# The next stage's first weight units on two token blocks, between the LayerNorms of the last two; LayerNorm sums by accumulators

## The diff under test

The first three units of the stages "v", "pw1" and "up" are computed on the two blocks normalised first, between the transposes of the third and fourth block (`turns_end`, `ahead`), and on the other two blocks at the start of the stage (`up_columns`). Two of these units have slots of their own (`f_hi`, `f_lo`), which share memory with attention's `prob` and `diff`; so the convolution's diagonal matrices, which lie there too, are built later, by ScalarE in place of GpSimd. LayerNorm's row sum is accumulated by the residual add, and the squares by ScalarE with an accumulator; the centred block goes to the buffer `gate`. The low part of the block before is subtracted ahead of the last step of a LayerNorm rather than behind it.

```diff
+AHEAD = 2
+AHEAD_STAGES = ("v", "pw1", "up")
...
+def ahead_place(u):
+
+    for n, start in enumerate(ahead_starts()):
+        if start <= u < start + AHEAD:
+            return n, u - start
+    return None
+
+
+def ring_number(u):
+
+    return u - AHEAD * sum(start <= u for start in ahead_starts())
...
+def first_half(b):
+
+    return slice(2 * P, SEQ) if order_of(b - 1) == ORDER else slice(0, 2 * P)
+
+
+def second_half(b):
+
+    return slice(0, 2 * P) if order_of(b - 1) == ORDER else slice(2 * P, SEQ)
...
+    prob = sb("prob", [P, 2, 2, SEQ])
+    diff = sb("diff", [P, 2, SEQ])
+    diffT = sb("diffT", [P, 2, SEQ])
+    f_hi = nc.alloc_sbuf_tensor_at("f_hi", [P, AHEAD, UNIT], f32r, offset=shared0)
+    f_lo = nc.alloc_sbuf_tensor_at("f_lo", [P, AHEAD, UNIT], f32r, offset=shared0 + AHEAD * UNIT * 4)
...
-        def diagonals(c):
-
-            n0 = sum(PE_TAPS[:c])
-            for k in range(PE_TAPS[c]):
-                n = n0 + k
-                if n >= DIAGS:
-                    pool.wait_ge(diag_used, n - DIAGS + 1)
-                at = col["dw_w", 0] + c * CONV_W + k
-                nc.gpsimd.tensor_scalar(diag[:, n % DIAGS, :], ident, cols[:, at:at + 1], 1.0,
-                                        ALU.mult, ALU.mult).then_inc(diag_done, 1)
...
+            def squares(s):
+
+                t = order_of(b - 1)[s]
+                act.wait_ge(mean_ready, TB * (b - 1) + s + 1)
+                nc.scalar.activation(ps[:, 2 * t:2 * t + 2, :], x_nat[:, t, :].rearrange("p (b n) -> p b n", b=2), ACT.Square,
+                                     bias=neg_mean[:, s % 2:s % 2 + 1], accum_out=sq_sum[:, s % 2:s % 2 + 1]).then_inc(sq_done, 1)
...
             if to_pooling(b):
                 act.wait_ge(a_lo_done, chunks_before(i, "down") + FC)
+            else:
+                if b % 2 and MIXER[i % 3] == "pooling":
+                    act.wait_ge(pw_done, 1)
+                for k in range(AHEAD):
+                    split_w(next_unit(i, half) + k)
+            squares(0)
             for s in range(TB):
+                if s < TB - 1:
+                    squares(s + 1)
                 if s == TB - 1 and not to_pooling(b):
-                    for k in range(LEAD):
-                        split_w(next_unit(i, half) + k)
+                    split_w(next_unit(i, half) + AHEAD)
                 transposed(b, s)
...
+                def diagonal(n):
+
+                    if n >= DIAGS:
+                        act.wait_ge(diag_used, n - DIAGS + 1)
+                    nc.scalar.activation(diag[:, n % DIAGS, :], ident, ACT.Copy,
+                                         scale=cols[:, tap_at[n]:tap_at[n] + 1]).then_inc(diag_done, 1)
...
-        def normalise(i, half, s, last_unit):
+        def normalise(i, half, s, last_unit, onward):
 
             n = 2 * i + half
             t = order_of(n)[s]
@@ -673,21 +750,24 @@
             xs, y = x_nat[:, t, :], ps[:, 2 * t:2 * t + 2, :].rearrange("p b n -> p (b n)")
             if mixer == "convolution":
                 dve.wait_ge(resid_ready, s + 1)
-                link(nc.vector.tensor_tensor(xs, xs, y, ALU.add))
-            else:
-                link(nc.vector.scalar_tensor_tensor(xs, xs, ALPHA, y, ALU.mult, ALU.add))
-            for h in range(2):
-                st = nc.vector.bn_stats(stats[:, s % 2, h, :], x_nat[:, t, h * BANK:(h + 1) * BANK])
-            link(st)
-            link(nc.vector.bn_aggr(mean_var[:, s % 2, :], stats[:, s % 2, :, :].rearrange("p h n -> p (h n)")))
-            nc.vector.tensor_scalar(var_eps[:, s % 2:s % 2 + 1], mean_var[:, s % 2, 1:2], EPS, None, ALU.add).then_inc(var_ready, 1)
+            part = slice(s % 2, s % 2 + 1)
+            link(nc.vector.scalar_tensor_tensor(xs, xs, 1.0 if mixer == "convolution" else ALPHA, y, ALU.mult, ALU.add,
+                                                accum_out=row_sum[:, part]))
+            nc.vector.tensor_scalar(neg_mean[:, part], row_sum[:, part], -1.0 / D, None, ALU.mult).then_inc(mean_ready, 1)
+            dve.wait_ge(mean_ready, TB * n + s + 1)
             if s == 0:
                 dve.wait_ge(ln_loaded, 32 * (n + 1))
                 if to_pooling(n + 1):
                     dve.wait_ge(bias_folded, 1)
-            link(nc.vector.scalar_tensor_tensor(xs, xs, mean_var[:, s % 2, 0:1], ln_gb[:, 0, :], ALU.subtract, ALU.mult))
+            centred = gate[:, :, :].rearrange("p b n -> p (b n)")
+            nc.vector.scalar_tensor_tensor(centred, xs, neg_mean[:, part], ln_gb[:, 0, :], ALU.add, ALU.mult).then_inc(ln_centred, 1)
+            dve.wait_ge(sq_done, TB * n + s + 1)
+            nc.vector.tensor_scalar(var_eps[:, part], sq_sum[:, part], 1.0 / D, EPS, ALU.mult, ALU.add).then_inc(var_ready, 1)
+            if s and onward:
+                transposed(n + 1, s - 1)
+            dve.wait_ge(ln_centred, TB * n + s + 1)
             dve.wait_ge(rstd_ready, TB * n + s + 1)
-            nc.vector.scalar_tensor_tensor(xs, xs, rstd[:, s % 2:s % 2 + 1], ln_gb[:, 1, :], ALU.mult, ALU.add).then_inc(x_new, 1)
+            nc.vector.scalar_tensor_tensor(xs, centred, rstd[:, part], ln_gb[:, 1, :], ALU.mult, ALU.add).then_inc(x_new, 1)
...
+            from_pooling = b % 2 and MIXER[i % 3] == "pooling"
+
+            def split_ahead():
+                for k in range(AHEAD):
+                    split_w(next_unit(i, half) + k)
+
+            if onward and not from_pooling:
+                split_ahead()
             for s in range(TB):
-                normalise(i, half, s, last_unit)
-                if s and onward:
-                    transposed(b, s - 1)
+                if s == TB - 1 and from_pooling:
+                    split_ahead()
+                normalise(i, half, s, last_unit, onward)
             if onward:
-                for k in range(LEAD):
-                    split_w(next_unit(i, half) + k)
+                split_w(next_unit(i, half) + AHEAD)
                 transposed(b, TB - 1)
...
+        def up_columns(u, bank, at):
+
+            split_ready(u)
+            for k in range(KD):
+                w = [x[:, k * P:(k + 1) * P] for x in (weight_hi(u), weight_lo(u))]
+                m = exact(ps[:, bank, at], w, (xT_hi[:, k, at], xT_lo[:, k, at]), k == 0, k == KD - 1)
+            return m
+
         def up(i, stage, n):
-            u0, g0 = unit0[i, stage], gated_before(i, stage)
+            u0, g0, bank = unit0[i, stage], gated_before(i, stage), up_bank(i, stage)
+            b = 2 * i + (stage == "up")
 
             def pair(c, it=None):
                 if g0 + c >= 2:
 
                     pe.wait_ge(gated, (0 if it is None else it * 2) + (g0 + c - 1))
                 for s in range(2):
-                    up_unit(u0 + 2 * c + s, 2 * (c % 2) + s, it)
-
-            pair(0)
-            pair(1)
-            with pe.Fori(0, n // 2 - 1) as it:
-                pair(2, it)
-                pair(3, it)
+                    up_unit(u0 + 2 * c + s, bank + 2 * (c % 2) + s, it)
+
+            turned(b)
+            for k in range(AHEAD + 1):
+                up_columns(u0 + k, bank + k, second_half(b)).then_inc(w_used, 1)
+            up_unit(u0 + AHEAD + 1, bank + AHEAD + 1)
+            if stage == "up":
+                with pe.Fori(0, n // 2 - 1) as it:
+                    pair(2, it)
+                    pair(3, it)
+            else:
+                for c in range(2, n):
+                    pair(c)
...
+        def ahead(b, k):
+
+            if k == 0:
+                pe.wait_ge(xT_hi_done, turned_before(b) + 2)
+                pe.wait_ge(xT_lo_done, turned_before(b) + 2)
+            i, stage = b // 2, "up" if b % 2 else UNITS[MIXER[b // 2 % 3]][0][0]
+            u0 = unit0[i, stage]
+            if stage == "v":
+                split_ready(u0 + k)
+                for t in order_of(b - 1)[:2]:
+                    v_block(u0, k, t)
+            else:
+                up_columns(u0 + k, up_bank(i, stage) + k, first_half(b))
+
+        def turns_end(b):
+
+            ahead(b, 0)
+            turn(b, 2)
+            ahead(b, 1)
+            turn(b, 3)
+            ahead(b, 2)
...
-                elif s and b < 2 * DEPTH:
+                elif s in (1, 2) and b < 2 * DEPTH:
                     turn(b, s - 1)
             if b < 2 * DEPTH and not to_pooling(b):
-                turn(b, TB - 1)
-                turned(b)
+                turns_end(b)
...
-                for c in range(KD):
-                    split_ready(unit0[i, "v"] + c)
+                v0 = unit0[i, "v"]
+                turned(2 * i)
+                for c in range(AHEAD + 1):
+                    for t in order_of(2 * i - 1)[2:]:
+                        m = v_block(v0, c, t)
+                    m.then_inc(w_used, 1)
+                for c in range(AHEAD + 1, KD):
+                    split_ready(v0 + c)
                     for t in ORDER:
-                        m = down_block((xT_hi[:, c, :], xT_lo[:, c, :]), unit0[i, "v"] + c, t, c == 0, c == KD - 1)
```

(137 more changed lines are left out.)

15 lines of the change are left out of this document (8 added, 7 removed).

## The program it belongs to

```python
for i in range(DEPTH):
    mixer, j = i % N_MIXERS, i // N_MIXERS
    if mixer == 0:
        h = _diff_attention(x, ...)
    elif mixer == 1:
        h = _conformer_conv(x, ...)
    else:
        h = _multiscale_pool(x, ...)
    x = _layer_norm(ALPHA * x + h, ln1_g[i], ln1_b[i])
    x = _layer_norm(ALPHA * x + _swiglu(x, ffn_w13[i], ffn_w2[i]), ln2_g[i], ln2_b[i])
...
def _layer_norm(x, g, b):
    mu = jnp.mean(x32, axis=-1, keepdims=True)
    var = jnp.mean(jnp.square(x32 - mu), axis=-1, keepdims=True)
    y = (x32 - mu) * lax.rsqrt(var + LN_EPS) * g + b
```

## Where the time went without the edit

| | |
|---|---|
| time, median of 3 runs | 2528.84 us (2527.17 to 2531.03) |
| profiled execution, its own time | 2529.83 us |
| its span | 2527.9 us |
| TensorE matmul, busy | 2290.3 us (91%) |
| TensorE weight load, busy (overlaps) | 1858.2 us (74%) |
| VectorE, busy | 1125.8 us (45%) |
| ScalarE, busy | 658.8 us (26%) |
| GpSimd, busy | 167.3 us (7%) |
| chain that ended last: TensorE, issue, VectorE | 61%, 25%, 12% |
| of it VectorE's convolution taps, L858 | 5% |
| TensorE waits for x_nat, L690, before transposes | 45.4 us in 12 waits |

### Profiler output for the unedited kernel

The page is one execution under the profiler, slowest core; times in us unless marked ns, Lnnn a source line. Parts: engine busy times, 40 slices in busy tenths (PEclk is TensorE's granted clock), DMA queues, the critical chain, the costliest instruction groups (busy, mean ns, idle before and its releaser), DMA issues.

```text
span 2527.9 us, 28695 instructions
## 1 busy us (share of the span) xinstructions
PE 2290.3 (91%) x10496; PEld 1858.2 (74%) x10496; DVE 1125.8 (45%) x1530; ACT 658.8 (26%) x995; POOL 167.3 (7%) x168
## 2 busy tenths in 40 slices
PE   6888679999989888999999799999888767999998
PEld 5655467888877787888888688888665546788886
DVE  2366463223357996222335522233535645322335
ACT  2233322222322102222221222232223332222221
POOL 0000010000014231100001000000000001000000
PEclk9899789999999999999999899999889978999999
DMA  5111014333224102433321233332211101433231
GB/s 176 51 34 42 17 51 116 100 100 93 99 60 131 60 18 68 141 100 94 97 99 59 84 100 97 91 103 91 92 51 34 42 17 50 117 100 99 86 105 58
DMA packets 256385, 203.40 MB, mean 80 GB/s; under 512 B 6224, under 2 KB 235600, under 8 KB 256320
## 3 DMA queue, kind: packets, MB, share of 16 engines
q1 hardware_dynamic: 252688, 189.49, 24.8%
q0 software_dynamic: 3632, 13.02, 1.7%
HBM read 200.39 MB, written 2.10 MB: 80 GB/s over the span
## 4 chain that ended last, share of the span: by engine, by line
PE 61%; issue 25%; DVE 12%; POOL 2%; ACT 0%; POOLq 0%; DVEq 0%; ACTq 0%
PE ps L959 20%; PE ps L960 20%; PE ps L961 20%; DVE hid L858 5%; POOL rstd L391 2%; DVE stats L680 1%; DVE w_lo L632 1%; DVE x_nat L690 1%; DVE x_nat L678 1%; DVE xT_lo L698 1%; PE ps L1296 1%; PE ps L1026 0%; DVE mean_var L682 0%; PE ps L1249 0%; DVE hid L854 0%
## 5 line engine op out<-in xcount | busy, mean ns | idle before, releaser
L959 PE MATMUL ps<-xT_hi,w_hi 128*128 128x512 f32 x1792 | 719.2, 401 | 21.1 <-DVE xT_lo L698 13.1
L960 PE MATMUL ps<-xT_lo,w_hi 128*128 128x512 f32 x1792 | 710.8, 397 | 0.0
L961 PE MATMUL ps<-xT_hi,w_lo 128*128 128x512 f32 x1792 | 709.2, 396 | 0.0
L632 DVE TENSOR_TENSOR w_lo<-raw,w_hi 128x1024 fp32r<-128x1024 f32 x352 | 425.2, 1233 | 375.4 <-ACT w_hi L405 374.9
L405 ACT ACTIVATE w_hi<-raw 128x1024 fp32r<-128x1024 f32 x352 | 369.8, 1057 | 714.9 <-PE ps L961 712.1
L959 PEld LDWEIGHTS ps<-xT_hi,w_hi 128*128 128x128 f32 x1792 | 345.6, 193 | 95.3 <-issue 15.7
L961 PEld LDWEIGHTS ps<-xT_hi,w_lo 128*128 128x128 f32 x1792 | 344.7, 192 | 73.8
L960 PEld LDWEIGHTS ps<-xT_lo,w_hi 128*128 128x128 f32 x1792 | 345.7, 193 | 70.8
L946 DVE TENSOR_TENSOR hid<-gate,ps 128x512 f32 x88 | 60.5, 687 | 709.7 <-PE ps L961 709.7
L959 PE MATMUL ps<-w_hi,a_hi 128*128 128x512 f32 x832 | 327.0, 393 | 10.8 <-ACT a_hi L408 10.8
L960 PE MATMUL ps<-w_lo,a_hi 128*128 128x512 f32 x832 | 325.2, 391 | 0.0
(11 more groups left out here) (114 smaller groups left out, 1708.2 us busy)
## 6 DMA issues: line engine op xcount, KB each, us to landing
raw<-in_w SPq DMA_DIRECT2D x264, 512.0 KB, 4.0
raw<-in_wqkv SPq DMA_DIRECT2D x48, 512.0 KB, 3.8
raw<-in_pw SPq DMA_DIRECT2D x24, 512.0 KB, 4.4
raw<-in_wo SPq DMA_DIRECT2D x16, 512.0 KB, 3.5
ln_gb<-in_g POOLq DMA_DIRECT2D x8, 512.0 KB, 4.1
ln_gb<-in_b POOLq DMA_DIRECT2D x8, 512.0 KB, 5.6
x_nat<-in_x SPq DMA_DIRECT2D x4, 512.0 KB, 6.3
out<-x_nat SPq DMA_DIRECT2D x4, 512.0 KB, 2.6
```

The lines of the kernel that those rows point to most:

```text
L632: nc.vector.tensor_tensor(w_lo[:, r, :], raw[:, r, :], w_hi[:, r, :].bitcast(f32), ALU.subtract).then_inc(w_lo_done, 1)
L959: nc.tensor.matmul(dst, lhs[0], rhs[0], start=start, stop=False, skip_group_check=check)
L960: nc.tensor.matmul(dst, lhs[0], rhs[1], start=False, stop=False, skip_group_check=check)
L961: return nc.tensor.matmul(dst, lhs[1], rhs[0], start=False, stop=stop, skip_group_check=check)
```

## A guess before measuring

TensorE was taken to set the end, idle and then at half clock at stage boundaries. 70 us less 8, about 6 and some 7, plus 3 at the start, gave 52 us saved: 2477 us, 2455 to 2502 in 8 cases of 10.

## Measured

New time over old: 0.9748, so faster.

The changed kernel takes 2465.87 us (median of 4 runs, 2465.04 to 2466.82) against 2529.94 us (median of 4 runs) for the kernel before: ratio 0.9748, 95% interval 0.9731 to 0.9765, so 64.1 us less. The profiled execution's span fell from 2527.9 to 2463.4 us, by 64.5 us.

The account below looks back on a forecast made before the run.

Parts of the forecast that it names:

- the worth of the early units at a boundary: At six of seven inner boundaries, early units fill 8.5 us idle and recover some 3 us of clock: 11.6 us each.
- remaining waits: At the six boundaries with early work, about 1 us of TensorE waiting stays at each, 6 us in all.
- second weight loads hide: At five boundaries with 256-column halves, loads stay hidden: 144 halves cost 17.4 us against 15.8, 1.6 us more.
- feared case: Second weight loads do not hide: 87 us added at five boundaries against 62 saved, about 2554 us; slower by over 0.2%: 0.06.
- the LayerNorm itself hardly gets shorter: In LayerNorm, bn_stats leaves VectorE, but centring, once parallel to GpSimd's 1.49 us power, now precedes it; low-part subtraction fits that wait.
- the last boundary: At the kernel's end, with no stage behind it, the changed LayerNorm gives about nothing.
- the convolution's term: At the convolution, VectorE's taps bound the stage anyway; with the place after pooling, some 7 us comes off the saving.
- the boundary behind pooling: After pooling, 11.6 us less a deduction for late weight splits, part of some 7 us shared with the convolution.
- The sum: Whole kernel: 70 us, less 8, 6 and some 7, with perhaps 3 at the start, gives 52 us saved.
- The start: At the kernel's start the change may give 3 us.

## Looking back

### Why the prediction was right in the main and wrong in three terms

**The main cause of the measured outcome** is that TensorE's wait for the last block's LayerNorm is filled with work of the next stage. At the five inner boundaries away from pooling the wait ahead of the last transposes fell from 5.9 us to between 0.69 and 0.83 us, the wait of 2.61 us behind them is gone, and the granted clock, 0.50 after these waits, stayed at 1.00. Three numbers show it: with the early units (the next stage's first three weight units, on the two blocks that are ready) and the old LayerNorm the kernel took 59.0 us less than before; with the new LayerNorm alone, 15.3 us less, and the wait was still 5.27 us; and with the last two blocks' transposes put ahead of the early units, and nothing else different from the changed kernel, it took 27.7 us more than that kernel. The 59.0 us hold about 9.5 us that came with the move of the convolution's diagonals, below; the early units were not run without that move.

**Right: the worth of the early units at a boundary.** The forecast was 8.5 us idle and 3 us of clock, 11.6 us each, less about 1 of remaining waits and, where weights are loaded twice, 1.6: 9.0 us, and 10.6 into attention, whose early units load no weights twice. With the early units and the old LayerNorm the four boundaries that lie neither ahead of the convolution nor next to pooling gave 9.42, 8.44 and 9.84 us and, into attention, 11.53. With the whole change they gave 11.04, 11.65, 11.44 and 13.30 us; the difference is the LayerNorm's, below.

**Right: second weight loads hide.** The feared case was that a half matmul does not hide its own weight load: 0.11 us of matmul plus 0.12 us of load. The trace has 0.120 us for a 256-column matmul with its own load, so 144 halves take 17.3 us; the forecast had 17.4. The Trainium skill's page "TensorE: Matmul & The Clock Gate", section "The mechanism", lists that weight loads overlap with matmuls in flight only when the row group differs. The paragraph above that list in the same section of the Trainium skill's page also has a load pulled ahead when it targets the background weight buffer. Here every load fills all 128 rows; by the row groups alone an estimate from the section "LDWEIGHTS (loading the stationary operand)" of that page of the Trainium skill would be 0.107 us of load on top of each matmul. The measured pace of 0.120 us does not agree with that, and the measurement decides; whether the background buffer is the reason, no run here shows.

**Wrong: "the LayerNorm itself hardly gets shorter".** The forecast kept GpSimd's power at 1.49 us and only moved the centring ahead of it, so the last boundary, with nothing behind it, was to give nothing. It gave 2.39 us, and on top of the early units the new LayerNorm gave 1.6 to 3.2 us in each of the five stretches between two LayerNorms away from pooling. Timeline of the last block, kernel before, then changed:

```profile
2518.91 1.21 DVE L678 SCALAR_TENSOR_TENSOR x_nat<-x_nat,ps 128x1024 f32<-128x1024 f32 x1
...
2521.80 1.28 DVE L688 SCALAR_TENSOR_TENSOR x_nat<-x_nat,mean_var,ln_gb 128x1024 f32<-128x1024 f32 x1
2521.96 1.52 POOL L391 TENSOR_TENSOR rstd<-var_eps,neg_half 128x1 f32<-128x1 f32 x1 [4.35 <-DVE var_eps L683]
2523.58 1.28 DVE L690 SCALAR_TENSOR_TENSOR x_nat<-x_nat,rstd,ln_gb 128x1024 f32<-128x1024 f32 x1 [0.51 <-POOL rstd L391]
```

```profile
2455.49 1.22 DVE L754 SCALAR_TENSOR_TENSOR x_nat<-x_nat,ps 128x1024 f32<-128x1024 f32 x1 [0.54 <-PE ps L1052]
...
2456.94 1.28 DVE L763 SCALAR_TENSOR_TENSOR gate<-x_nat,neg_mean,ln_gb 128x1024 f32<-128x1024 f32 x1
...
2458.45 0.55 POOL L439 TENSOR_TENSOR rstd<-var_eps,neg_half 128x1 f32<-128x1 f32 x1 [4.89 <-DVE var_eps L765]
2459.10 1.28 DVE L770 SCALAR_TENSOR_TENSOR x_nat<-gate,rstd,ln_gb 128x1024 f32<-128x1024 f32 x1 [0.73 <-POOL rstd L439]
```

From the add's start to the last step's end the block took 5.95 us before and takes 4.89 now. The power on 128 x 1 numbers needs 0.55 us; before, it was issued 0.16 us into VectorE's centring, which reads two operands from SBUF, and ended 0.40 us after it. One of the 32 powers of the kernel before ran while VectorE stood idle, and it took 0.56 us:

```profile
1387.20 0.56 POOL L391 TENSOR_TENSOR rstd<-var_eps,neg_half 128x1 f32<-128x1 f32 x1 [2.69 <-DVE var_eps L683]
```

So the 1.5 us were mostly a wait for VectorE, and the parallelism that the forecast thought was lost had not been there.

**Wrong: the convolution's term.** The forecast took something off there, as VectorE's taps bound that stage, and did not price the move of the diagonal matrices from GpSimd to ScalarE at all. The stretch saved 14.26 us, the most of any. With the diagonals built by GpSimd again, and its four residual adds back between them and so beside the taps, it took 9.55 us more; without the move, then, the rest of the change brought 4.71 us there. So the limit by the taps was real, and taking GpSimd's work from beside them lifted it; how much of it is the diagonals and how much the adds is not shown. The taps take 744 ns in the mean, where they took 801, and in the chain that ended last the convolution is now led by TensorE's diagonal products (64.53 us without a break), where VectorE's taps led it before.

**Wrong: the boundary behind pooling.** The forecast kept most of 11.6 us there, less something for late weight splits. The stretch lost 0.38 us. TensorE's waits there were only moved: 7.37, 5.39 and 2.61 us before, 5.45, 3.99, 5.22 and 0.70 us in the changed kernel, 15.4 us in sum both times. On ScalarE the two early splits stand ahead of the first squares and wait for pooling's last product, so VectorE stood waiting 12.0 us for these squares. With the first two blocks' squares ahead of the splits the stretch took 5.0 us less and the waits sum to 10.5 us; a wait of 5.2 us for VectorE's low parts, the cause that the forecast named, is left in both, and one of 4.6 us ahead of the second block's transposes. The old LayerNorm, which needs no ScalarE, has the stretch at 405.7 us with the early units: behind pooling the new LayerNorm costs 5.7 us.

**The sum.** The forecast was 52 us, the traces have 64.5. The largest miss is at the four boundaries first named: 37.6 us by the forecast's terms (three times 9.0, and 10.6), 47.4 measured, and 8.2 of the 9.8 us between them are the new LayerNorm's, which the forecast put at nothing. The end gave 2.4 us for nothing. The convolution and the boundary behind pooling were to give 11 us together and gave 13.9; that this is near is luck, since the one gained 14.26 us and the other lost 0.38. The start was to give 3 us and gave 0.80, which is no more than scatter: three kernels with the same first attention as the changed one took 350.8 to 352.9 us up to there, the changed one 351.6. In the feared case the forecast set 62 us against the double loads; by its own terms it is 60, which changes nothing here.

### What to carry to other kernels

At a stage boundary ask which work of the next stage needs only the blocks that are ready, and put it on TensorE between the transposes of those that are not: that fills the wait and keeps the clock. A shorter chain alone moves the last wait without removing it; here it was worth some 13 us away from pooling, with the early work or without, and it cost 5.7 us where its new step stood in a queue behind a wait. Before an engine's queue gets a new early task, look at what the task waits for and what stands behind it on that queue, and price every part that a change moves, also those moved only because memory is shared.

### What the runs showed of the hardware

GpSimd and VectorE hold each other up. A power of 128 x 1 numbers took 0.55 us beside an idle VectorE or one that reads PSUM and 1.5 us beside a VectorE instruction with two SBUF operands; and convolution taps with two SBUF operands (0.75 us at most in the changed kernel) reached 2.89 us when GpSimd's adds ran beside them. The Trainium skill's page "SBUF — State Buffer", section "SBUF: two separate sides", calls the pair of ports that the two engines share an exclusive lock, held for the whole instruction, also against a VectorE instruction with two SBUF inputs. The traces agree: each power that took 1.5 us ended 0.40 to 0.42 us after VectorE's instruction did.

A 256-column matmul on high and low parts with a new weight load of 128 x 128 each time ran at a pace of 0.120 us at a granted clock of 1.00.
